# Expert programs of ScalarE and VectorE written out instead of looped, and expert results given back in pairs

## The edit

ScalarE and VectorE run the four pairs as straight code instead of a loop (TensorE already did). The second expert of a pair has its own `y_hi` and `y_lo`; both results of a pair are given back together, once, after the second unit of the next pair, and once after the last. `pickT` has one more block, of zeros, since the first pair gives back the two (cleared) buffers. TensorE waits for the copies of the gathers 4 to 7 behind the last unit of a pair instead of ahead of it. A filler tensor goes away and a small tensor is folded into another, which puts all later tensors at addresses of 64 modulo 128 bytes instead of 0.

```diff
@@ plan_fills
-            if j == BACK_AT:
+            if j == BACK_AT and x == 0:
                 for i in range(4):
-                    f.add(f"back {x} {i}", 4 + i)
+                    f.add(f"back {i}", 4 + i)
@@ tensors
         with ExitStack() as stack:
-            raw_more = tensors(stack)("raw_more", [P, RING - 2 * SLOTS, UNIT // 2])
+            sb = tensors(stack)
+            raw_more = sb("raw_more", [P, RING - 2 * SLOTS, UNIT // 2])
+            y_hi1, y_lo1 = sb("y_hi1", [P, D], f32r), sb("y_lo1", [P, D], f32r)
...
-        std = sb("std", [P, TT])
-        root_of_eps = sb("root_of_eps", [P, 1])
+        std = sb("std", [P, TT + 1])
+        root_of_eps = std[:, TT:TT + 1]
         rstd = sb("rstd", [P, TT])
-        sb("gap", [P, GAP // 4])
...
-            pickT = sb("pickT", [P, NE + 1, SEQ], f32r)
+            pickT = sb("pickT", [P, NE + 2, SEQ], f32r)
@@ ScalarE
-                with t.loop(NE // 2, {**unit_loops("pair", fill_loops("pair")), y_hi_ready: 4}, NE // 2):
+                for _ in t.turns(NE // 2, {**unit_loops("pair", fill_loops("pair")), y_hi_ready: 4}):
                     expert(0)
                     expert(1)
@@ VectorE
                         if j == 0:
                             dve.wait_ge(*t.read("gslot"))
-                            dve.wait_ge(*t.free(f"back {x} 3"))
+                            dve.wait_ge(*(t.read("y 0 1") if x else t.free("back 3")))
...
-                        if j in (BACK_AT, BACK_AT + 1):
-                            give_back(f"back {x}", (0, 1) if j == BACK_AT else (2, 3))
+                        if x == 0 and j in (BACK_AT, BACK_AT + 1):
+                            give_back("back", (0, 1) if j == BACK_AT else (2, 3))
...
-                with t.loop(NE // 2, {**unit_loops("pair", fill_loops("pair")), **per_pair}, NE // 2) as i_pair:
+                for i_pair in t.turns(NE // 2, {**unit_loops("pair", fill_loops("pair")), **per_pair}):
@@ TensorE
-                        for part, y in enumerate((y_hi, y_lo)):
+                        for part, y in enumerate((y_hi[0], y_lo[0], y_hi[1], y_lo[1])):
                             last = mm(ps[:, 256 * j:256 * j + 256], y[:, kt * P:kt * P + P],
-                                      pickT[:, ds(e, 1), :].rearrange("p a n -> p (a n)"),
-                                      start=part == 0, stop=part == 1)
+                                      pickT[:, e + part // 2, :], start=part == 0, stop=part == 3)
...
-                            if j == UPE - 1 and x:
-                                for i in (4, 5, 6, 7):
-                                    pe.wait_ge(*t.read(f"next {i}"))
...
-                        if j == BACK_AT:
-                            give_back(f"back {x}", e)
+                        if j == BACK_AT and x == 0:
+                            give_back("back", e)
...
+                    for i in (4, 5, 6, 7) if x else []:
+                        pe.wait_ge(*t.read(f"next {i}"))
@@ GpSimd
-            nc.gpsimd.memset(pickT[:, 0, :].bitcast(f32), 0.0)
-            nc.gpsimd.memset(y_hi[:, :].bitcast(f32), 0.0)
-            nc.gpsimd.memset(y_lo[:, :].bitcast(f32), 0.0).then_inc(zeros_ready, 1)
+            nc.gpsimd.memset(pickT[:, 0:2, :].bitcast(f32), 0.0)
+            nc.gpsimd.memset(y_hi[0][:, :].bitcast(f32), 0.0)
+            nc.gpsimd.memset(y_lo[0][:, :].bitcast(f32), 0.0)
+            pool.wait_ge(*t.full("utok 7"))
+            nc.gpsimd.memset(y_hi[1][:, :].bitcast(f32), 0.0)
+            nc.gpsimd.memset(y_lo[1][:, :].bitcast(f32), 0.0).then_inc(zeros_ready, 1)
```

More of the change, by code:

```diff
@@ L322 @@
 SPREAD_BANK = 7
-GAP = 416
 FIRST_SPLITS = {2: 8, 3: 9, 5: 10}
@@ L345, in backbone @@
         with ExitStack() as stack:
-            raw_more = tensors(stack)("raw_more", [P, RING - 2 * SLOTS, UNIT // 2])
+            sb = tensors(stack)
+            raw_more = sb("raw_more", [P, RING - 2 * SLOTS, UNIT // 2])
+            y_hi1, y_lo1 = sb("y_hi1", [P, D], f32r), sb("y_lo1", [P, D], f32r)
+        sb = tensors(ctx)
         u_hi = sb("u_hi", [P, KT, NT], f32r)
@@ L427, in backbone @@
             hT_lo = sb("hT_lo", [P, 2, 4, P], f32r)
-            y_hi = sb("y_hi", [P, D], f32r)
-            y_lo = sb("y_lo", [P, D], f32r)
+            y_hi = [sb("y_hi0", [P, D], f32r), y_hi1]
+            y_lo = [sb("y_lo0", [P, D], f32r), y_lo1]
             gslot = sb("gslot", [P, NE])
@@ L696, in _ @@
             copy(ro_hi[:, :, :], cols("router").rearrange("p (k c) -> p k c", c=NE)).then_inc(small_hi, 1)
-            nc.scalar.activation(root_of_eps[:, :], cols("eps"), ACT.Sqrt)
+            nc.scalar.activation(root_of_eps, cols("eps"), ACT.Sqrt)
             def squares(kt, width):
@@ L912, in _ @@
                     ps = bank_of(f"PT {i}")
-                    copy(pickT[:, 2 * i + 1:2 * i + 3, :], ps[:, :].rearrange("p (e n) -> p e n", e=2)
+                    copy(pickT[:, 2 * i + 2:2 * i + 4, :], ps[:, :].rearrange("p (e n) -> p e n", e=2)
                          ).then_inc(read_of(f"PT {i}"), 1)
@@ L940, in expert @@
                                 ps = bank_of(f"y {x} {half}")
-                                copy(y_hi[:, 512 * half:512 * half + 512], ps[:, :], scale=gcol[:, :]
+                                copy(y_hi[x][:, 512 * half:512 * half + 512], ps[:, :], scale=gcol[:, :]
                                      ).then_inc(y_hi_ready, 1)
-                with t.loop(NE // 2, {**unit_loops("pair", fill_loops("pair")), y_hi_ready: 4}, NE // 2):
+                for _ in t.turns(NE // 2, {**unit_loops("pair", fill_loops("pair")), y_hi_ready: 4}):
                     expert(0)
@@ L1506, in expert @@
                                 ps = bank_of(f"y {x} {half}")
-                                STT(y_lo[:, c_], ps[:, :], gcol[:, :], y_hi[:, c_].bitcast(f32),
+                                STT(y_lo[x][:, c_], ps[:, :], gcol[:, :], y_hi[x][:, c_].bitcast(f32),
                                     ALU.mult, ALU.subtract).then_inc(read_of(f"y {x} {half}"), 1)
-                with t.loop(NE // 2, {**unit_loops("pair", fill_loops("pair")), **per_pair}, NE // 2) as i_pair:
+                for i_pair in t.turns(NE // 2, {**unit_loops("pair", fill_loops("pair")), **per_pair}):
                     for x in range(2):
```

## The computation

```python
def swiglu(u, w1, w3, w2):
    return (jax.nn.silu(u @ w1) * (u @ w3)) @ w2

def moe_swiglu(xf, router, w1, w3, w2):
    ...
    logits = xf.astype(jnp.float32) @ router.astype(jnp.float32)
    top_v, top_i = lax.top_k(logits, TOP_K)
    gates = jax.nn.softmax(top_v, axis=-1).astype(xf.dtype)
    ...
    xb = xf[tok_buf].reshape(nblk, ROUTE_BLOCK, dm)
    ...
    yb = lax.map(expert_block, (xb, blk_e)).reshape(cap, dm)
    return jnp.zeros_like(xf).at[tok_buf].add(yb * gate_buf[:, None])
```

## Where the time went without the edit

| what | value |
|---|---|
| time, median of 3 runs | 1761.03 us (1754.14 to 1762.11) |
| the profiled execution | 1754.03 us, its span 1752.2 us |
| TensorE matmuls | busy 1682.7 us, 96% |
| TensorE weight loads (beside the matmuls) | busy 1374.9 us, 78% |
| VectorE | busy 1310.4 us, 75% |
| ScalarE | busy 931.6 us, 53% |
| GpSimd | busy 41.3 us, 2% |
| HBM read | 405.49 MB, 232 GB/s over the span |
| mean granted TensorE clock | 0.986 of full |

### Its profile

One profiled execution on the slowest core, in us unless ns is written; L12 is line 12 of the kernel. 1 busy time (PEld: TensorE's weight loads), 2 busy tenths in 40 slices (PEclk: granted clock), 3 DMA queues, 4 the chain that ended last, 5 costly groups with the idle time before them and its releaser, 6 DMA issues.

```text
span 1752.2 us, 25019 instructions
## 1 busy us (share of the span) xinstructions
PE 1682.7 (96%) x8292; PEld 1374.9 (78%) x8292; DVE 1310.4 (75%) x1817; ACT 931.6 (53%) x1223; POOL 41.3 (2%) x35
## 2 busy tenths in 40 slices
PE   7999998999999999999879999999998999999997
PEld 2776887788888888887778888878887888878886
DVE  3665666686766645656667899798987999889987
ACT  3434246332122123432547777677776777777775
POOL 0000010200000000100120000000000000000000
PEclk9999999899999999999989999999999999999999
DMA  8564201275555544252118999899997999989993
GB/s 316 181 216 145 96 25 49 82 229 177 175 179 192 190 146 144 83 182 73 48 55 284 394 327 381 302 345 369 347 367 257 379 360 361 348 279 373 342 385 134
DMA packets 111580, 408.17 MB, mean 233 GB/s; under 512 B 12384, under 2 KB 12384, under 8 KB 111328
## 3 DMA queue, kind: packets, MB, share of 16 engines
q1 hardware_dynamic: 111456, 406.59, 65.1%
HBM read 405.49 MB, written 1.05 MB: 232 GB/s over the span
## 4 chain that ended last, share of the span: by engine, by line
PE 89%; DVE 5%; issue 3%; ACT 2%; DMA 1%; POOL 0%; DVEq 0%; ACTq 0%; SPq 0%; POOLq 0%
PE bank L1524 26%; PE bank L1526 26%; PE bank L1525 26%; DVE wlo L968 1%; PE bank L1617 1%; PE bank L1971 1%; PE bank L2059 1%; PE bank L1582 1%; PE bank L1604 1%; DMA raw<-stream 1%; PE bank L1989 1%; PE bank L1702 1%; PE bank L1553 1%; PE bank L1836 1%; DVE h L1446 0%
## 5 line engine op out<-in xcount | busy, mean ns | idle before, releaser
L677 ACT ACTIVATE whi<-raw 128x1024 fp32r<-128x1024 f32 x456 | 460.1, 1053 | 363.1 <-PE bank L1526 351.5
L968 DVE TENSOR_TENSOR wlo<-raw,whi 128x1024 fp32r<-128x1024 f32 x456 | 538.0, 1220 | 79.7 <-ACT whi L677 78.1
L1524 PE MATMUL bank<-whi,xe_hi 128*128 128x512 f32 (+1 forms) x768 | 293.1, 382 | 10.6 <-DVE wlo L968 10.6
L968 DVE TENSOR_TENSOR wlo<-raw_more,whi 128x1024 fp32r<-128x1024 f32 x240 | 282.3, 1220 | 17.2 <-ACT whi L677 13.1
L1525 PE MATMUL bank<-wlo,xe_hi 128*128 128x512 f32 (+1 forms) x768 | 288.5, 376 | 0.0
L1526 PE MATMUL bank<-whi,xe_lo 128*128 128x512 f32 (+1 forms) x768 | 288.5, 376 | 0.0
L1524 PE MATMUL bank<-u_hi,whi 128*128 128x512 f32 (+1 forms) x672 | 250.1, 372 | 13.5 <-DVE wlo L968 5.3
L677 ACT ACTIVATE whi<-raw_more 128x1024 fp32r<-128x1024 f32 x240 | 243.1, 1055 | 34.1 <-PE bank L1526 31.3
L1526 PE MATMUL bank<-u_hi,wlo 128*128 128x512 f32 (+1 forms) x672 | 247.6, 368 | 0.0
L1525 PE MATMUL bank<-u_lo,whi 128*128 128x512 f32 (+1 forms) x672 | 247.3, 368 | 0.0
L1524 PEld LDWEIGHTS bank<-whi,xe_hi 128*128 128x128 f32 x768 | 144.8, 188 | 40.7 <-DVE wlo L968 14.2
(11 more groups left out here) (246 smaller groups left out, 1990.7 us busy)
## 6 DMA issues: line engine op xcount, KB each, us to landing
raw<-stream SPq DMA_DIRECT2D x528, 512.0 KB, 5.9
raw_more<-stream SPq DMA_DIRECT2D x240, 512.0 KB, 6.0
h<-tokens SPq DMA_DIRECT2D x1, 2048.0 KB, 14.1
out<-result SPq DMA_DIRECT2D x4, 256.0 KB, 2.6
par<-params SPq DMA_DIRECT2D x1, 721.5 KB, 4.2
```

The costliest lines, as they stand in the source:

```text
L677: nc.scalar.activation(whi[slot_of_split(n)][:, c], src, ACT.Copy).then_inc(hi_ready, 1)
L968: TTn(wlo[slot_of_split(n)][:, c], raw_half(n, i)[0], whi[slot_of_split(n)][:, c].bitcast(f32), ALU.subtract).then_inc(lo_ready, 1)
L1524: mm(dst, a_hi, b_hi, start=start, stop=False)
```

## Timing with the edit

The edit saved 1.6% of the run time.

The changed kernel takes 1730.3 us (median of 4 runs, 1728.74 to 1736.77) where the kernel before takes 1760.9 us: a ratio of 0.9841, 95% interval 0.9805 to 0.9877. The profiled execution has a span of 1726.7 us against 1752.2, so 25.5 us less. The forecast was 12.2 us. The medians differ by more, 30.6 us, and some 5 us of that go with the granted clock of TensorE. The profiled execution of the kernel before has a mean granted clock of 0.986, that of the changed kernel 0.985, so these two are alike; in the 22 further runs of the kernel before, those under 1754 us have 0.986 or 0.987 and those over 1758 us 0.982 or less.

The account below looks back on a forecast made before the run. TensorE was taken to set the time in the expert layer. Idle time won back, 14.1 us, less 1.9 us for added matmuls gave 12.2 us: 1761.0 - 12.2 = 1748.8, predicted as 1748 us, range 1740 to 1757.

Parts of the forecast that it names:

- the loops: Turn from pair to pair: ScalarE's loop end, 3.12 us in issue, delays the splits; written out, nearly all 14.1 us return.
- I give the new addresses no price: Later tensors at new addresses: no term in the sum, so no effect on the time was counted.
- 10.6 us of waits for weights: Expert layer, mostly turns of pairs: TensorE matmuls wait for wlo from VectorE; nearly all expected back.
- 3.4 us of waits for xe_lo: Ahead of each pair's last unit, over four pairs; moved behind it, the wait has about 2.6 us of matmuls before it.
- The added matmuls: Zero results returned ahead of the first pair: 160 matmuls for 144, the sixteen costing 1.91 us.
- The way to slower: Expert layer: straight ScalarE and VectorE programs stall on fetch, 24 us lost, 1773 us; slower by over 0.5% had chance 0.07.

## Review

### Why the prediction had the direction right and about half of the gain

The kernel became 1.7% faster by the medians (1760.9 to 1730.3 us; 1.6% by the ratio of the runs) where 0.7%, a sum of 12.2 us, was forecast. The main cause of the gain is the loops of ScalarE and VectorE, the second is the addresses. The gain in the expert layer, 24.0 us by the profiles, has three parts, found by adding the parts of the change one after another to the kernel before:

| kernel | expert layer to the end | less |
|---|---|---|
| before | 815.0 us | |
| loops of ScalarE and VectorE written out | 802.5 us | 12.5 |
| and the later tensors at the changed addresses | 794.7 us | 7.8 |
| and the later wait, results returned in pairs (the whole change) | 791.0 us | 3.7 |

**The main cause was named rightly, though not all that it is made of: the loops.** The prediction said that at the turn of a pair ScalarE stands still at the end of its loop, splits the next weights late, and TensorE waits for them through VectorE. With the loops written out alone the pause of 3.43 us and two table loads of 1.28 us vanish from ScalarE's turn, the waits of TensorE for weight remainders vanish altogether, and the expert layer takes 12.5 us less, the largest part. The prediction spoke of the pause alone; from the end of y_hi to the first split ScalarE lost 4.72 us (1131.19 to 1135.91), of which one table load is 1.28, and no run separates the pause from the loads. The Trainium skill's page "Runtime: NRT & Kernel Launch", section "Instruction fetch mechanics", says that a taken branch whose target is not at hand makes the engine wait for a fetch. This trace agrees in so far as the pause goes with the loop. Four instruction packets were transferred in the 6 us from the pause on at each of the three turns, against one in the same place at a turn with the loops out; that ScalarE waited for them is not shown.

**The step that failed: "I give the new addresses no price".** The prediction put the move of the later tensors at nothing, without a reason. It is worth 7.8 us. With the loops written out, moving the later tensors by 64 bytes and nothing else took the median step, from the start of one matmul to the start of the next, from 232 to 229 ns. In the expert layer TensorE then hardly rests (5.7 us of listed waits in 802.5), so 3 ns on each of 2976 matmuls of 512 columns make 8.9 us; 8.6 are there at the last matmul with weights, and 0.8 go again behind it, where the final norm ran at a lower granted clock. That it is the address of the stationary operand, the block that TensorE loads ahead of a matmul, was shown by moving xe alone, with the loops written out: the matmuls with xe stepped at 227 ns then, those with hT, which had stayed, at 232. No row of idle time could show this: a busy share of 100% looks the same at 232 and at 229 ns a matmul.

**Idle time was read too small.** The prediction took 10.6 us of waits for weights and 3.4 us of waits for xe_lo as the price of both (14.0, which it counted as 14.1). A matmul is listed at 0.40 us while the next one starts 0.23 us after it, so the first 0.16 us or so of each stall is hidden under a listed end. In the kernel before, the last gather and the matmul that waited for xe_lo stand so (timeline of TensorE):

```profile
1125.35 0.64 PE L1971 MATMUL bank<-pick,utok_lo 128*128 128x256 f32 x4
1126.85 0.49 PE L1524 MATMUL bank<-whi,hT_hi 128*128 128x512 f32 x1 [0.86 <-DVE xe_lo L1436]
```

Four matmuls at 0.12 us a step would have let the next one start at 1125.83; it started 1.02 us later, and only 0.86 us is listed. In the changed kernel the same pair of rows stands 0.48 us apart (1122.82 and 1123.30). Nine such stalls at the turns would make 1.4 of the 1.9 us by which the loops brought more than 10.6; the other 0.5 lies behind the last matmul with weights, where the two profiles took 15.75 and 15.27 us. By the same count four waits for xe_lo were worth 4.1 us, not 3.4. The Trainium skill's page "Perfetto Trace Analysis", section "Summary: the profiler window per engine type", says that a TensorE instruction's listed end is an estimate; this trace agrees, by these two rows.

**The added matmuls were counted rightly and priced too high.** Sixteen more matmuls for the zeros ahead of the first pair are there, 160 for 144. But a return of 32 matmuls at a turn lengthened it less than the second return inside the pair had cost: from the kernel with loops out and the new addresses to the changed one, the stretch inside the pair fell from 30.36 to 28.24 us (2.12), while the three turns, free of their wait of 1.02 us, rose only from 35.40, 35.20 and 35.20 us to 36.12 each (1.74, 1.94 and 1.94). The third part of the table, 3.7 us, is 4.1 us of waits for xe_lo less what the sixteen matmuls cost: by difference 0.4 us, where the prediction took 1.9.

The three terms together are the 11.8 us between the sum of the prediction and the 24.0 us: 7.8 for the addresses, 2.6 for idle time (1.9 and 0.7) and 1.5 for the added matmuls, less the 0.1 that was counted too much.

**The way to slower did not happen.** Long straight programs of ScalarE and VectorE were feared to stall on their fetch while weights stream in. The changed kernel's turns are 36.12 us each with TensorE busy throughout, and instruction transfers over one of the two instruction queues fell from 0.45 to 0.34 MB, with 1.13 MB over the other in both kernels.

The division rests on one profile of each kernel. The ratios of the timed runs (0.9913 with the loops out, 0.9877 with the addresses as well, 0.9841 with the whole change) put the loops first too, with intervals of about 0.3% each, too wide to tell the two smaller parts apart in size. The 1.5 us gained ahead of the expert layer are not assigned to any part. The 5.1 us by which the medians differ more (30.6 us) than the profiles (25.5 us) go with the granted clock: over all rounds the kernel before ran from 1753 to 1764 us, at a mean granted clock from 0.987 down to 0.980.

### What to carry to other kernels

Where an engine is busy all the time, compare the step from one instruction to the next with that of a like instruction elsewhere in the same trace: here the dense layer's matmuls with u as stationary operand stepped at 227 ns and the experts' at 232, before any change, and that gap was the price of an address. When one engine of a tight ring runs a loop, price its turn by the stall of the engine at the end of the ring, and measure that stall from start to start: listed idle time gave 0.86 us where the starts gave 1.02. And put back or add one part at a time: a change with four parts was faster with one of them altered again (1720.3 against 1730.3 us, with 64 bytes of padding).

### What the runs showed of the hardware that was not expected

The step from the start of one matmul to the start of the next (128 x 128 stationary, 512 columns moving, 4-byte operands, granted clock 1.00) depends in these runs on where the stationary operand lies in a partition. Medians over the expert layer (xe, hT) and the dense layer (hid, u), ns, by the address modulo 512; the moving weights were at 128 in all kernels:

| stationary at | xe | hT | hid | u |
|---|---|---|---|---|
| 128 | 227 | 227 | 227 | 227 |
| 64 | 229 to 230 | 229 | 233 | |
| 0 | 232 | 232 | 232 | |
| 448 | 233 | 233 | 229 | |

The same residue (the remainder of the address divided by 512) gave the same step for the same tensor in different kernels, within 1 ns, and at addresses 512 bytes apart (xe at 185472 and 185984, both 227; hT at 209920 and 210432, both 232). That xe and hT differ in one and the same kernel when only xe is moved ties it to the operand itself. Open: whether the fast place is 128 as such or the residue that the moving weights have, and whether the period is 512 or 256, since no run moved the weights or tried other residues; and why hid orders 448 and 64 the other way round. The residue of the stationary operand is not all that counts: at 448 the three products with hid stepped at 232, 229 and 226 ns (high by high, high by low, low by high).
